# Scores of a gated recurrence on TensorE: ten full-tile products become forty products of 32 by 32 in the diagonal blocks

## The diff under test

The product across the tiles goes first. Levels 3 to 6 and the diagonal are no longer formed as whole tiles: for each of them and each tile, four products of 32 columns by 32 rows fill the four diagonal blocks, each in its own 32 partitions of PSUM. Eleven matmuls of the program for a head become forty-one, in front of the pieces of levels 0 to 2, which stay as they are. What lies outside of the diagonal blocks of those regions is no longer written by these products; the masks do not take it from there.

```diff
                 region = [[sps[:, r // 2, (r % 2 * 2 + m) * P:(r % 2 * 2 + m + 1) * P] for r in range(4)] for m in range(M)]
+                pe.matmul(tps[:, 0, 0:P], wk[:, LEVELS, 0:P], wk[:, LEVELS, P:S], start=True, stop=True)
+                for r in range(4):
+                    for m, c0 in enumerate(at):
+                        for s in range(0, P, 32):
+                            b = wk[:, 3 + r, c0 + s:c0 + s + 32]
+                            pe.matmul(region[m][r][s:s + 32, s:s + 32], b, b, start=True, stop=True)
                 for m, c0 in enumerate(at):
-                    for r in range(4):
-                        w = wk[:, 3 + r, c0:c0 + P]
-                        pe.matmul(region[m][r], w, w, start=True, stop=True)
-                    pe.matmul(tps[:, 1, c0:c0 + P], hk[:, c0:c0 + P], hq[:, c0:c0 + P], start=True, stop=True)
-                pe.matmul(tps[:, 0, 0:P], wk[:, LEVELS, 0:P], wk[:, LEVELS, P:S], start=True, stop=True)
+                    for s in range(0, P, 32):
+                        pe.matmul(tps[s:s + 32, 1, c0 + s:c0 + s + 32], hk[:, c0 + s:c0 + s + 32],
+                                  hq[:, c0 + s:c0 + s + 32], start=True, stop=True)
```

## The program it belongs to

```python
def hgrn2_chunked(q, k, v, log_f):            # CHUNK = 64, 8 heads of 128
    def step(state, inp):
        qn, kn, vn, fn = inp
        b = jnp.cumsum(fn, axis=2)
        inter = jnp.einsum('bhtk,bhkv->bhtv', qn * jnp.exp(b), state)
        diff = b[:, :, :, None, :] - b[:, :, None, :, :]
        decay = jnp.exp(jnp.where(causal, diff, 0.0)) * causal_f
        a = jnp.einsum('bhtk,bhtsk,bhsk->bhts', qn, decay, kn)
        o = inter + jnp.einsum('bhts,bhsv->bhtv', a, vn)
        ...
```

## Baseline

| | |
|---|---|
| median of three runs | 1883.29 us (1882.03 to 1883.4) |
| profiled execution, its own time | 1882.59 us |
| profiled execution, span | 1880.7 us |
| TensorE matmul (PE) busy | 1839.4 us, 98% of the span, 9040 instructions |
| TensorE weight load (PEld) busy | 1525.7 us, 81%, 9040 instructions |
| VectorE (DVE), ScalarE (ACT), GpSimd (POOL) busy | 72%, 53%, 11% |
| DMA | 424.05 MB, mean 225 GB/s |
| granted TensorE clock, mean | 0.993 of full speed |

### One profiled run, no edit

The page is one execution under the profiler, slowest core; times in us unless marked ns, Lnnn a source line. Parts: engine busy times, 40 slices in busy tenths (PEclk is TensorE's granted clock), DMA queues, the critical chain, the costliest instruction groups (busy, mean ns, idle before and its releaser), DMA issues.

```text
span 1880.7 us, 24046 instructions
## 1 busy us (share of the span) xinstructions
PE 1839.4 (98%) x9040; PEld 1525.7 (81%) x9040; DVE 1352.0 (72%) x1949; ACT 991.8 (53%) x1359; POOL 202.1 (11%) x256
## 2 busy tenths in 40 slices
PE   5989999999999999999999999999999999999997
PEld 3768788889888878888888888888888888888886
DVE  6979999998987878757756544488875456665555
ACT  6664555546446445544644644566664445443464
POOL 0000002100000000210000000044431020031001
PEclk9989999999999999999999999999999999999999
DMA  9989978965986976744465556554454655657562
GB/s 352 371 317 346 327 241 303 322 215 184 340 290 237 359 256 233 237 157 157 128 223 183 192 187 199 192 169 158 156 173 161 199 180 181 196 182 246 180 195 96
DMA packets 211825, 424.05 MB, mean 225 GB/s; under 512 B 7680, under 2 KB 12684, under 8 KB 210316
## 3 DMA queue, kind: packets, MB, share of 16 engines
q1 hardware_dynamic: 209788, 414.94, 65.4%
q10 hardware_dynamic: 1936, 7.76, 1.0%
HBM read 418.45 MB, written 4.21 MB: 225 GB/s over the span
## 4 chain that ended last, share of the span: by engine, by line
PE 92%; DMA 3%; DVE 2%; ACT 2%; issue 1%; SPq 0%; DVEq 0%; POOLq 0%; POOL 0%; ACTq 0%
PE acc L684 28%; PE acc L686 27%; PE acc L685 27%; DMA raw<-in_w_in 2%; DVE scr L2074 1%; DMA raw<-in_w_mod 1%; PE tps L725 1%; PE sps L1076 1%; PE tps L765 1%; ACT w_hi L1414 0%; PE sps L893 0%; PE sps L892 0%; ACT proj L1389 0%; PE sps L996 0%; PE tps L988 0%
## 5 line engine op out<-in xcount | busy, mean ns | idle before, releaser
L1855 DVE TENSOR_TENSOR w_lo<-raw,w_hi 128x1024 fp32r<-128x1024 f32 (+1 forms) x580 | 721.1, 1250 | 456.2 <-ACT w_hi L1242 453.9
L1242 ACT ACTIVATE w_hi<-raw 128x1024 fp32r<-128x1024 f32 (+1 forms) x580 | 606.7, 1050 | 773.8 <-PE acc L686 692.9
L684 PE MATMUL acc<-w_hi,ht_hi 128*128 128x512 f32 (+1 forms) x2304 | 910.3, 395 | 0.5 <-issue 0.4
L686 PE MATMUL acc<-w_hi,ht_lo 128*128 128x512 f32 (+1 forms) x2304 | 894.1, 388 | 0.0
L685 PE MATMUL acc<-w_lo,ht_hi 128*128 128x512 f32 (+1 forms) x2304 | 892.3, 387 | 0.0
L686 PEld LDWEIGHTS acc<-w_hi,ht_lo 128*128 128x128 f32 x2304 | 432.4, 188 | 90.2
L684 PEld LDWEIGHTS acc<-w_hi,ht_hi 128*128 128x128 f32 x2304 | 432.8, 188 | 87.3 <-issue 2.9
L685 PEld LDWEIGHTS acc<-w_lo,ht_hi 128*128 128x128 f32 x2304 | 433.3, 188 | 83.3
L1985 DVE SCALAR_TENSOR_TENSOR scr<-raw,vcol,scr 128x512 f32<-128x512 f32 x154 | 110.9, 761 | 4.9 <-issue 0.4
L2074 DVE SCALAR_TENSOR_TENSOR scr<-raw,vcol,scr 128x1024 f32<-128x1024 f32 x56 | 68.1, 1279 | 6.1 <-DMA raw<-in_w_mod 5.9
L1985 DVE SCALAR_TENSOR_TENSOR proj<-raw,vcol,proj 128x512 f32<-128x512 f32 x70 | 52.3, 788 | 1.9
(11 more groups left out here) (305 smaller groups left out, 1475.2 us busy)
## 6 DMA issues: line engine op xcount, KB each, us to landing
raw<-in_w_in SPq DMA_DIRECT2D x208, 1024.0 KB, 5.1
raw<-in_w_mod SPq DMA_DIRECT2D x64, 1024.0 KB, 5.8
raw<-in_w_mod SPq DMA_DIRECT2D x64, 512.0 KB, 6.6
raw<-in_w_out SPq DMA_DIRECT2D x32, 1024.0 KB, 5.2
raw<-in_w_o SPq DMA_DIRECT2D x16, 1024.0 KB, 5.1
raw<-in_w_ple_gate SPq DMA_DIRECT2D x16, 1024.0 KB, 5.1
raw<-in_w_b_out SPq DMA_DIRECT2D x8, 1024.0 KB, 5.2
raw<-in_w_a_out SPq DMA_DIRECT2D x8, 1024.0 KB, 5.1
```

The costliest lines, as they stand in the source:

```text
L684: pe.matmul(o, hi_m, w_hi[:, slot, u, 0:width], start=start, stop=False)
L686: mm = pe.matmul(o, lo_m, w_hi[:, slot, u, 0:width], start=False, stop=stop)
L1242: act.activation(w_hi[:, x % SPL, :, 0:width], raw[:, j, 2 * (x % halves):2 * (x % halves) + 2, 0:width], ACT.Copy).then_inc(hi_ready, 1)
L1855: dve.tensor_tensor(w_lo[:, x % SPL, :, 0:width], raw[:, j, 2 * (x % halves):2 * (x % halves) + 2, 0:width], w_hi[:, x % SPL, :, 0:width]. ...
```

## Expected

Taking TensorE as the bound, it forecast heads falling from 2.55 to 1.44 us (0.22 wide, 0.1 turn, 1.12 narrow), saving 8.9 us over eight: 1883.3 to 1874.4 us, 8 in 10 between 1871.5 and 1879.5.

## Measured

The edit saved 0.67% of the run time.

The changed kernel takes 1870.57 us (median of four runs, 1868.74 to 1871.75) beside 1883.35 us for the kernel before: a ratio of 0.9933, with a 95% interval of 0.992 to 0.9945. It is 12.8 us faster.

A forecast was written before the change was run, and what follows sets the result against it.

The forecast's parts named there:

- TensorE bounds the kernel where the heads run: Stretch with heads: PE busy all 50 us, DMA at half; time given back should come off the end nearly whole.
- The two wide records: Per head after the change: 2 records of 128 by 128 remain, forecast at 0.22 us.
- the turn to narrow tiles: Per head, the switch from wide to narrow tiles, forecast at 0.1 us.
- The old narrow pieces: The 32 narrow records after the wide ones in a head, read at 0.55 us before the change.
- The 32-wide pieces of the kernel before: Existing narrow records of 32 columns, filling two column groups in turn, read at about 15 ns each.
- should overlap no worse: Eighty new narrow records per head fill four column groups; estimated at 14 ns each, 1.12 us a head.
- The 10 ns that the prediction also named: Lower price for each new narrow record in the heads, giving a gain of 11.4 us.
- The other side: In heads, issue or weight loads fall behind: 45 ns a record, head 1.4 us longer, 1894 us; slower 0.06.
- The order: Sequence of wide and narrow products in a head; the forecast counted one 0.1 us turn, with no separate gain.

## Review

### Why the prediction was right in direction and too small in size

The main cause of the measured outcome is the overlap of products on different groups of 32 columns of TensorE's array (and of the 32 PSUM partitions that each group fills, as the two go together in every run). A head's 20 full-tile records of 0.11 us, two for each float32 product, became 80 records of 32 by 32 that go round four groups and start every 8 to 9 ns. With the same 80 records put in an order that stays on one group for twenty records at a time, a record took 28 ns on average and the kernel 1882.44 us beside 1882.35 us for the kernel before: no gain at all. With two groups in turn it took 15 ns a record and 1873.34 us. The work that is skipped outside of the diagonal blocks is worth nothing in the order by groups, as four records of 28 ns cost what one full-tile record cost (112 ns and 0.11 us).

- *TensorE bounds the kernel where the heads run, and what a head gives back comes off the end.* Right. A head fell from 3.10 to 1.53 us; 8 x 1.57 = 12.6 us, the spans differ by 12.6 us, and the measured medians by 12.8 us. PE stayed busy all 50 us of a stretch of 50 with heads.
- *The two wide records 0.22 us, the turn to narrow tiles 0.1 us.* Right: the first narrow record started 0.31 us after the first wide one. The old narrow pieces behind them kept their price, 0.55 us before and 0.54 us after.
- *The 32-wide pieces of the kernel before cost 15 ns each on two groups; the new ones fill four and "should overlap no worse"; 14 ns each, 1.12 us a head.* This is the step that failed. The 15 ns were read rightly: the new products on two groups cost just that. But the sum then put nearly the same price, 14 ns, on an order with four groups, as if the number of groups did not enter it. Each group starts a record about every 32 ns, alone or beside others, so twice the groups mean nearly half the price. On four it is 8.9 ns from first start to last, and the eighty records took 0.70 us. The difference, 0.42 us a head, is 3.4 us over eight; 1874.4 - 3.4 = 1871.0 us, which is the measured time within its spread. The 10 ns that the prediction also named, with a gain of 11.4 us, stood nearer but was kept for the edge of the range.
- *The other side: issue or weight loads can't keep up with so many short products, 45 ns a record, 1894 us.* It did not happen. There is a floor of this kind, but a low one: on four groups 16 by 16 records started every 6.3 ns at first and then every 8.3 ns, the pace of the larger ones. Which part of the engine sets the 8.3 ns is not shown. Half the block saved 0.03 us a head; blocks smaller than that were not tried.
- *The order.* Putting the one wide product back between the new and the old narrow ones kept 10.1 of the 12.8 us. With it in front a head is 0.37 us shorter in the trace, 3.0 us for eight (the medians differ by 1.7 us), which is more than two turns of 0.1 us. The prediction counted one turn to narrow tiles in the kernel before and one in the changed kernel, and so gave the order no term; that was right, as the kernel before had only one run of narrow products too.

The Trainium skill says in "TensorEngine Tiling (Array Packing)", section "Available Configurations", that an array of 128 by 32 tiles has four of them, and in "Key Properties" that they run independently and that a change of the tiling mode drains the engine. The traces agree with the first two by 6, 12 and 24 records alive on one, two and four groups. The 0.37 us a head for two more changes between wide and narrow tiles fit a drain, though no run shows the drain itself.

What stays open is what sets the 32 ns within one group. It is not the columns: with 16 of them in place of 32 the twenty records in a row kept their pace (2.23 us for eighty both times). The weights, or the output partitions that come with them, have a part in it: with 16 of them a group's records started every 25 ns at first (28 records of 176 ns alive on four groups); 16 weights with one group at a time were not tried. The Trainium skill has a rule for the price of an instruction and one for the weight load in "TensorE: Matmul & The Clock Gate": a floor of about 25 ns for a matmul of 1 to 64 columns (section "Back-to-back issue gap"), and a weight load of its columns divided by 1.2 in ns (section "LDWEIGHTS"), by which 32 weights would take an estimated 27 ns. The 25 ns measured with 16 weights lie at that floor; the 32 ns measured with 32 weights lie above both figures, so neither rule alone gives them.

### What to carry to other kernels

When a product is needed only in diagonal blocks, cutting it to blocks of 32 pays through the order: let consecutive products go round all four groups of 32 output partitions, and keep products of one tile width together. Read the price of such a product from the distance of starts, or from how many records are alive at one instant, and note over how many groups the rows that it is read from went: from one group to two, and from two to four, it fell to little more than half (28, 15 and 8.9 ns). Before choosing still smaller pieces, see whether the price still falls with size: here eighty records took 0.66 us with blocks of 16 by 16 and 0.70 us with 32 by 32.

### What the runs showed of the hardware that was not expected

- Within one group a 32-wide float32 record started about every 32 ns, whether the group ran alone, beside one other or beside three (6, 12 and 24 records alive). The averages of 28, 15 and 8.9 ns are not quite in that proportion: in the orders by one and two groups the first records of the next groups overlap with the last of those before, and on four the run slows for a while after its first thirty or so records and then goes on at 8.3 ns a record. What slows it there is not shown.
- Records of another group did not wait for the order of the program: in the order by groups the second group's first record started at 1248.78 us, ahead of three records of the first group that stand before it in the program (the last at 1248.87 us).
- Streaming 16 columns in place of 32 changed next to nothing in either order: 2.23 us for eighty records on one group both times, about 0.7 us on four. Half of the weights did: 25 ns in place of 32 within a group, until the 8.3 ns a record for all four groups set the pace.
- The records' own durations, whose ends the profiler models, hid all of this: 196 or 197 ns whether a record cost 28 or 8.9 ns.
